# Turning of normed projection tiles moved from two to three tiles behind the products; first head of the dilated stage loaded before the barrier, onto the raw weights' place

## The chip, the cores and the metric

The kernel runs on one core of a Trainium2 chip. A core has five engines, each with its own instruction stream: PE (TensorE, matrix products and transposes, results in PSUM), DVE (VectorE), ACT (ScalarE), POOL (GpSimd) and SP (SyncE, which here issues nearly all DMAs). They meet only at semaphores: an instruction may wait until a counter reaches a value. The metric is device time in microseconds (us) from the first to the last instruction and what lies around it; three executions of the kernel before took 4149.84, 4153.61 and 4157.04 us, the median 4153.61.

## The reference, cut to what matters

The reference is a first block (projections, two attentions, a product, a gate) and then a second block of two layers. What the change touches are the projections of both and the dilated attention of the second:

```python
def rms_norm(x, g):
    y = xf * lax.rsqrt(jnp.mean(xf * xf, axis=-1, keepdims=True) + EPS)
    return (y * g).astype(x.dtype)

# first block
proj = jnp.einsum('bsd,de->bse', xn, w_in[i])
qa, ka, va, za, qb, kb, vb, zb = jnp.split(proj, cuts, axis=-1)
qa = rms_norm(qa.reshape(B, S, H_DIFF, 2, DH_DIFF), q_norm_a[i])   # ka, qb, kb alike
...
# second block, for each of two layers
h = rms_norm_2(x, g_norm_mix[l]) * (1.0 + sc1[:, None]) + sh1[:, None]
q_d, k_d, v_d, cq, ckv, k_rope = jnp.split(h @ w_in[l], cuts, axis=-1)
q_d = rms_norm_2(q_d.reshape(B, S, N_HEADS_DIL, HEAD_DIM), g_q_dil[l])   # k_d alike
o_dil = dilated_attention(q_d, k_d, v_d, positions, slopes)
o_mla = latent_attention(cq, ckv, k_rope, ...)   # norms cq, ckv; q = cq @ w_q_up; kv = ckv @ w_kv_up
```

The sequence has 1024 tokens, the model 1024 columns, the dilated attention 8 heads of width 64, the latent attention 8 heads of 64+32. All is float32: each product is made of three matmuls on a high and a low part of both operands.

## The kernel before, in words

The program is a row of stages with a barrier between most of them. Projection stages are `pj1` (first block) and `pj2` (once per layer of the second). A projection stage is a list of 64 tiles of 128 tokens, worked in one order by all engines. For a tile n with norm, the steps are:

- PE: the product ("dense", L481 to L483, into one of four PSUM banks, n%4), 24 matmuls for a full tile, 6 for a tile of `mq` (queries up from the latents), 3 for one of `mkv` (keys and values up).
- ACT: squares of the product (L759, `SQ`); DVE: their sums (L775, `ss`); POOL: the inverse roots (L849 to L856, `rs`).
- DVE: the normed tile into `QN` (L793; this frees the PSUM bank, semaphore `free`), for the latents and `mq` also a rotation (L2233 to L2237), and then the semaphore `qn` (L800).
- PE: four transposes of `QN` (L700, semaphore `tr`); ACT: the high part out of PSUM (L743, `hi`); DVE: the low part (L809, `lo`); SP: the store of both, or for the latents they stay in SBUF.

Every engine runs one loop over n. In the kernel before PE makes in its turn n the product of tile n and then the transposes of tile n-2; ACT the squares of n and then the high part of n-2; DVE the sums of n, the low part of n-2, then the normed tile of n-1 (in the rounds of two or three tiles below: of the whole round, at its last tile); SP the store of n-3. The product of tile n waits for the normed tile n-4 (`free`). `QN` has three slots, `HI`/`LO` three, and the value buffer `VB` two in `pj2`.

The order of `pj2` is: tiles 0 to 7 latents (kind `lat`, 416 columns); tiles 8 to 23 alternately dilated queries and `mq`; tiles 24 to 39 alternately dilated keys and the other `mq`; tiles 40 to 63 in rounds of dilated values and two `mkv` tiles. In both stages the second half of the input's transposes (L644, 16 in turn 1 and 16 in turn 2) is still made in the loop, ahead of the transposes of QN; what they give is split by DVE (L605), ACT (L612) and POOL (L619).

Weights come in pieces of 128x1024: SP loads one into `RAW` (three slots), ACT makes the high part (L412), POOL the low part (L430), into a ring of six; a plan says in which turn each is split, ahead of the squares on ACT and of the roots on POOL.

After `pj2` each engine goes through a barrier; SP reaches it when all stores have landed. Then the dilated stage: for each head SP loads queries (`QSd`), keys high and low (`KHd`, `KLd`, each twice, for both halves of the partitions) and for every two heads values (`VSd`, `VFS`), in the first head also a table of distances `ND` (8 blocks of 128x688) and `LM`. POOL copies the queries by classes into `QCd` (L1704); PE makes scores (L1485, L1486), DVE adds `ND` and takes the maximum (L1617: unit 0 needs block 0, unit 1 blocks 1 to 3, unit 4 blocks 4 to 7, each of the three with its own semaphore), ACT the exponential.

Of the kernel before, what the change touches and what calls it, by code (L numbers as in the profile page):

```python
# [14 lines left out]
P = 128  # L15
# [41 lines left out]
N_IN1, N_OUT, N_GATE = 32, 8, 10  # L57
ST_SLOTS = 3
EARLY = 4
FIRST_PIECES = N_IN1 + N_OUT + N_GATE  # L60
# [81 lines left out]
def build_program(nc, A, out):  # L142
# [20 lines left out]
    with ExitStack() as ctx:  # L163
# [140 lines left out]
        PTdh, PTdl = sb("PTdh", [P, 2, 6, 512], F32R, c2), sb("PTdl", [P, 2, 6, 512], F32R, c2)  # L304
        VSd, VHLd, OTd = sb("VSd", [P, 2, T, P], c=c2), sb("VHLd", [P, 2, T, P], F32R, c2), sb("OTd", [P, 2, 512], c=c2)
        QSd, KHd, KLd = sb("QSd", [P, 2, S], F32R, c2), sb("KHd", [P, 2, S], F32R, c2), sb("KLd", [P, 2, S], F32R, c2)
        QCd = sb("QCd", [P, 2, T, P], F32R, c2)
        Pd = sb("Pd", [P, 3, DIL_KEYS], c=c2)
# [7 lines left out]
        Pm, VHLm = sb("Pm", [P, 2, S], c=c2), sb("VHLm", [P, 2, T, P], F32R, c2)  # L316
        VSm, OTm = sb("VSm", [P, 2, T, P], c=c2), sb("OTm", [P, 2, 512], c=c2)
        sb("dil_values", [P, 2 * T * P], c=c2)
        QMh, QMl = sb("QMh", [DQ, 2, S], F32R, c2), sb("QMl", [DQ, 2, S], F32R, c2)
        KMh, KMl = sb("KMh", [DQ, 2, S], F32R, c2), sb("KMl", [DQ, 2, S], F32R, c2)  # L320
        PTml = sb("PTml", [P, 2, T, 512], F32R, c2)
        c2.close()
# [354 lines left out]
        def stored(s, m):  # L677

            return (s["st0"], s["st1"], s["st2"])[m % ST_SLOTS]

# [8 lines left out]
        def proj_pe(who, pj):  # L689
# [12 lines left out]

            for n in range(pj.nt + 2):
                if n < pj.nt:
# [13 lines left out]
                if n in (1, 2):  # L718
                    pj.turned.groups(e, KC + 4 * n - 4, KC + 4 * n)
                if n - 2 in pj.tr:  # L720
                    transposes(n - 2)
                if pj.mod and n >= MOD_LAG + 9 and (n - MOD_LAG - 9) % KC == 0 and (n - MOD_LAG - 9) // KC < 6:
# [10 lines left out]
        def proj_act(who, pj):  # L733
# [11 lines left out]

            for n in range(pj.nt + 2):
                if pj.mod and 0 <= n - 3 < N_MOD:
                    pj.mod.load(e, n - 3)
                for piece in pj.plan.splits(n):
                    w_split_high(e, piece)  # L750
                if n in pj.sq:
                    kd, i = pj.kinds[pj.tiles[n][0]], pj.sq[n]
                    e.wait_ge(s["full"], L * pj.nt + n + 1)
                    if i >= 2:
                        e.wait_ge(s["sqf"], L * pj.nsq + i - 1)
                    if kd["kind"] == "z":
                        e.activation(SQ[:, i % 2, :], ps[:, n % 4, :], ACT.Tanh, scale=0.5).then_inc(s["sq"], 1)
                    else:
                        e.activation(SQ[:, i % 2, 0:kd["w"]], ps[:, n % 4, 0:kd["w"]], ACT.Square).then_inc(s["sq"], 1)  # L759
                if n - 2 in pj.tr:  # L760
                    high(n - 2)

        def proj_dve(who, pj):
# [48 lines left out]

            for n in range(pj.nt + 2):
                if n in pj.tr:
                    sums(n)
                if n in pj.vz and n not in pj.tr:
# [12 lines left out]
                    e.drain().then_inc(s["v"], 1)  # L829
                if n - 2 in pj.tr:  # L830
                    low(n - 2)
                for k in pj.normed[n]:
                    normed(k)
# [30 lines left out]
        def proj_sp(who, pj):  # L864
# [7 lines left out]

            for n in range(pj.nt + 3):
                for piece in pj.plan.loads(n):
                    w_load(e, piece)
                if pj.mod and n - MOD_LAG - 12 in (2 * KC, 5 * KC):
                    pj.mod.store_gate(e, (n - MOD_LAG - 12) // KC)
                if n - 1 in pj.vz and n - 1 not in pj.tr:
                    v_store(n - 1)
                if n - 3 in pj.tr:  # L880
                    m = pj.tr[n - 3]
                    j, t = pj.tiles[n - 3]
                    e.wait_ge(s["lo"], L * pj.ntr + m + 1)
                    pj.kinds[j]["store"](e, t, m, stored(s, m))
# [813 lines left out]
        def dil_pool(who, a):  # L1698
# [7 lines left out]

            queries(0)
            for u in range(N_UNITS - T):
                h, t = divmod(u, T)
# [34 lines left out]
        def head_loads(e, a, h):  # L1744
# [12 lines left out]
            if a.kind == "na":  # L1757
# [3 lines left out]
                for a2 in range(2):  # L1761
                    e.dma_start(NAB[64 * a2:64 * a2 + 64, slot, :].rearrange("p (a b) -> p a b", b=GRID_W),
                                NAB_d[h][:, 1 - a2:1 - a2 + NA_E, GRID_W - 1:2 * GRID_W - 1]).then_inc(ld, 16)
            if a.kind == "dil" and h == 0:
                e.dma_start(ND[:, 0, :], ND_d[0]).then_inc(s["nd0"], 16)

        def value_loads(e, a, p):
# [14 lines left out]
        def heads_sp(who, a):  # L1782
            e, s = who.e, a.s
            for h in range(0 if a.kind == "dil" else 1, 8):
                if h >= 2:
                    e.wait_ge(s["full"], a.u0 + 8 * (h - 1))
                head_loads(e, a, h)
                if h % 2 == 0:
                    value_loads(e, a, h // 2)
# [204 lines left out]
        def dil_attention(who, L):  # L1994
            e, key, s = who.e, who.key, AT["dil"]
            if key == "sp":
                e.dma_start(LM[:], A["logstep"]).then_inc(s["pos"], 16)
            if key == "pool":
                e.wait_ge(s["pos"], L * 16 + 64)
            band_heads(who, Heads("dil", L, 1 + 2 * L))  # L2000
# [529 lines left out]
```

## Time and profile before

| what | value |
|---|---|
| median of 3 runs (lowest, highest) | 4153.61 us (4149.84, 4157.04) |
| profiled execution | 4149.27 us, span 4147.5 us |
| mean granted TensorE clock | 0.967 |
| busy: PE, DVE, ACT, POOL | 93%, 51%, 37%, 40% |
| `pj1` | about 38 to 440 us |
| `pj2` of the two layers | about 1065 to 1331 and 2625 to 2888 us |

The profiled execution is one run; its time is 4.3 us below the median. A clock of 1.00 in a stretch is TensorE's upper level (2.4 GHz), 0.50 the lower (1.2 GHz). In a row of the timeline the first number is the start, the second the duration; in brackets stands how long the engine was idle before it and which instruction ended that.

### The profile page before, as it was taken

Reading aid. Unit: us, or ns where it says so; the run is one execution under the profiler, and the core shown is the slowest. Engines: PE = TensorE matmul, PEld = TensorE weight load, DVE = VectorE, ACT = ScalarE, POOL = GpSimd, SP = SyncE. Lnnn points to the kernel's source line nnn. Section 1 sums busy time; section 2 is a strip of 40 time slices with the busy share of each in tenths; the row PEclk is TensorE's granted clock in tenths of the full one; section 3 lists DMA queues with packets and bytes.
Section 4 is the critical chain, followed back from the end, with each engine's and each line's share of the span. In section 5 each row is a group of like instructions: output and inputs, shape, how many; then the busy total and the mean of one; then the engine's idle time right before and its main releaser. Section 6 shows DMA issues by size and latency. Waiting matters only on the chain.

```text
span 4147.5 us, 52773 instructions
## 1 busy us (share of the span) xinstructions
PE 3842.5 (93%) x19336; PEld 3208.6 (77%) x19336; DVE 2110.7 (51%) x3607; ACT 1529.8 (37%) x2777; POOL 1651.6 (40%) x1426
## 2 busy tenths in 40 slices
PE   5999798889798999998999999798999998999999
PEld 4888677767676888877888888676888877888887
DVE  4443587613565767644544532565767643323233
ACT  3221366621432767622111122332766622221221
POOL 4442136531553630036444444553630035444442
PEclk9999899999899999999999999899999999999999
DMA  5775855331245432122323221245432121111111
GB/s 175 213 192 144 162 143 122 76 132 51 99 124 148 123 76 62 31 97 92 102 97 82 92 82 41 99 121 149 125 76 62 36 92 63 56 45 51 51 41 56
DMA packets 285849, 402.33 MB, mean 97 GB/s; under 512 B 43892, under 2 KB 206836, under 8 KB 285044
## 3 DMA queue, kind: packets, MB, share of 16 engines
q1 hardware_dynamic: 278680, 373.79, 32.1%
q10 hardware_dynamic: 6912, 25.17, 2.2%
q8 instruction: 155, 2.54, 0.3%
q14 instruction: 102, 0.84, 0.1%
HBM read 311.60 MB, written 96.45 MB: 98 GB/s over the span
## 4 chain that ended last, share of the span: by engine, by line
PE 70%; issue 11%; POOL 7%; DVE 5%; POOLq 2%; ACT 2%; DVEq 1%; SPq 1%; DMA 1%; ACTq 0%
PE ps L481 6%; PE ps L483 6%; PE ps L482 6%; PE ps L2347 5%; PE ps L2349 5%; PE ps L2348 5%; PE ps L2365 5%; PE ps L2367 5%; PE ps L2366 5%; PE ps L1821 3%; POOL rs L856 2%; POOL WL L430 2%; PE ps L1495 1%; PE ps L1485 1%; PE ps L1486 1%
## 5 line engine op out<-in xcount | busy, mean ns | idle before, releaser
L430 POOL TENSOR_TENSOR WL<-RAW,WH 128x1024 fp32r<-128x1024 f32 x226 | 555.9, 2474 | 733.8 <-ACT WH L412 723.9
L481 PE MATMUL ps<-WH,XTh 128*128 128x512 f32 (+1 forms) x1536 | 617.6, 402 | 57.1 <-POOL WL L430 35.1
L482 PE MATMUL ps<-WH,XTl 128*128 128x512 f32 (+1 forms) x1536 | 604.5, 394 | 0.0
L483 PE MATMUL ps<-WL,XTh 128*128 128x512 f32 (+1 forms) x1536 | 604.5, 394 | 0.0
L412 ACT ACTIVATE WH<-RAW 128x1024 fp32r<-128x1024 f32 x226 | 233.8, 1058 | 792.9 <-PE ps L2367 363.2
L2387 DVE TENSOR_TENSOR X<-ps,X 128x512 f32<-128x512 f32 x512 | 349.3, 689 | 258.6 <-PE ps L2367 257.5
L2365 PE MATMUL ps<-WH,Hh 128*128 128x512 f32 x1024 | 403.3, 394 | 15.0 <-issue 10.9
L2347 PE MATMUL ps<-XTh,WH 128*128 128x512 f32 x1024 | 401.6, 392 | 14.8 <-issue 11.6
L2378 DVE TENSOR_TENSOR MT<-ps,MT 128x512 f32<-128x512 f32 x128 | 88.6, 692 | 625.6 <-ACT MT L2401 620.6
L2366 PE MATMUL ps<-WH,Hl 128*128 128x512 f32 x1024 | 400.3, 391 | 0.0
L2348 PE MATMUL ps<-XTl,WH 128*128 128x512 f32 x1024 | 400.2, 391 | 0.0
L2349 PE MATMUL ps<-XTh,WL 128*128 128x512 f32 x1024 | 400.1, 391 | 0.0
L2367 PE MATMUL ps<-WL,Hh 128*128 128x512 f32 x1024 | 400.1, 391 | 0.0
L481 PEld LDWEIGHTS ps<-WH,XTh 128*128 128x128 f32 x1536 | 296.5, 193 | 123.0 <-issue 57.3
L483 PEld LDWEIGHTS ps<-WL,XTh 128*128 128x128 f32 x1536 | 295.4, 192 | 59.0
L2416 POOL TENSOR_TENSOR Hl<-MT,Hh 128x512 fp32r<-128x512 f32 x128 | 165.5, 1294 | 438.9 <-ACT Hh L2405 438.9
L482 PEld LDWEIGHTS ps<-WH,XTl 128*128 128x128 f32 x1536 | 296.4, 193 | 54.3
L2365 PEld LDWEIGHTS ps<-WH,Hh 128*128 128x128 f32 x1024 | 193.2, 189 | 64.0 <-DVE X L2387 12.8
L2401 ACT ACTIVATE MT<-ps 128x512 f32<-128x512 f32 x128 | 76.4, 597 | 434.7 <-PE ps L2349 429.3
L2347 PEld LDWEIGHTS ps<-XTh,WH 128*128 128x128 f32 x1024 | 193.4, 189 | 56.0 <-issue 16.0
L2367 PEld LDWEIGHTS ps<-WL,Hh 128*128 128x128 f32 x1024 | 193.3, 189 | 40.8
L2349 PEld LDWEIGHTS ps<-XTh,WL 128*128 128x128 f32 x1024 | 193.3, 189 | 40.7
(257 smaller groups left out, 7821.5 us busy)
## 6 DMA issues: line engine op xcount, KB each, us to landing
RAW<-w_all SPq DMA_DIRECT2D x232, 512.0 KB, 3.6
WM<-w_mod ACTq DMA_DIRECT2D x48, 512.0 KB, 4.3
WM<-w_mod SPq DMA_DIRECT2D x48, 512.0 KB, 3.8
X_d<-X SPq DMA_DIRECT2D x2, 4096.0 KB, 12.0
QSd<-QA_d SPq DMA_DIRECT2D x16, 512.0 KB, 3.7
KHd<-KA_d SPq DMA_DIRECT2D x32, 256.0 KB, 5.7
KLd<-KA_d SPq DMA_DIRECT2D x32, 256.0 KB, 6.2
X<-X_d SPq DMA_DIRECT2D x2, 4096.0 KB, 13.0
```

Of the source, the lines that this page charges most:

```text
L412: e.activation(w_high(n), w_raw(n), ACT.Copy).then_inc(w_rounded, 1)
L430: e.tensor_tensor(w_low(n), w_raw(n), w_high(n).bitcast(F32), ALU.subtract).then_inc(w_ready, 1)
L481: e.matmul(bank, a, w, start=(kc == 0), stop=False)
L482: e.matmul(bank, b, w, start=False, stop=False)
L483: j = e.matmul(bank, a, l, start=False, stop=(kc == K - 1))
L2347: e.matmul(bank, w, xh, start=(kc == 0), stop=False)
L2348: e.matmul(bank, w, xl, start=False, stop=False)
L2349: j = e.matmul(bank, l, xh, start=False, stop=(kc == KC - 1))
L2365: e.matmul(bank, Hh[:, half, et, tq], w, start=(et == 0), stop=False)
L2366: e.matmul(bank, Hl[:, half, et, tq], w, start=False, stop=False)
L2367: j = e.matmul(bank, Hh[:, half, et, tq], l, start=False, stop=(et == 1))
L2387: e.tensor_tensor(X[:, t, cs], ps[:, 4 + (step * 16 + k) % (3 if mod else 4), :], X[:, t, cs], ALU.add).then_inc(s["yt"], 1)
```

## The change

A constant `TURN_LAG = 3` takes the place of the 2 in the projections' loops: in turn n PE transposes tile n-3, ACT and DVE take the high and low part of n-3, SP stores n-4; the loops are one turn longer. Nothing else of a tile moves.

In `pj2`, SP's loop gets the loads of the dilated stage's head 0 in turn 50 (of 64), behind a wait that all raw weight pieces of the stage are split and that the stores of queries and keys up to the last key tile have landed. For that the tiles of the dilated stage are laid out anew: slot 0 of queries and keys lies upon `RAW`. The stage after (latent attention) is laid out so that its first head still fits beside the dilated stage's last. After the barrier SP now issues block 0 of `ND`, then `LM`, then the values; and POOL waits for `LM` after its first copies of queries.

```diff
@@ projections, PE (ACT and DVE alike)
-            for n in range(pj.nt + 2):
+            for n in range(pj.nt + TURN_LAG):
...
-                if n - 2 in pj.tr:
-                    transposes(n - 2)
+                if n - TURN_LAG in pj.tr:
+                    transposes(n - TURN_LAG)
@@ projections, SP
-            for n in range(pj.nt + 3):
+            for n in range(pj.nt + TURN_LAG + 1):
                 for piece in pj.plan.loads(n):
                     w_load(e, piece)
+                if pj.s is PJ["pj2"] and n == pj.nt - 14:
+                    e.wait_ge(w_ready, FIRST_PIECES + L * LAYER_PIECES + N_IN2)
+                    last_key = max(m for k, m in pj.tr.items() if pj.tiles[k][0] == 3)
+                    for i in range(ST_SLOTS):
+                        e.wait_ge(stored(s, i), L * 64 * uses(pj.ntr, i) + 64 * uses(last_key + 1, i))
+                    head_loads(e, Heads("dil", L, 1 + 2 * L), 0)
...
-                if n - 3 in pj.tr:
-                    m = pj.tr[n - 3]
+                if n - TURN_LAG - 1 in pj.tr:
+                    m = pj.tr[n - TURN_LAG - 1]
@@ layout
-        QSd, KHd, KLd = sb("QSd", [P, 2, S], F32R, c2), sb("KHd", [P, 2, S], F32R, c2), sb("KLd", [P, 2, S], F32R, c2)
+        QKd = sb("QKd", [P, 2, 3, S], F32R, c2)
+        QSd, KHd, KLd = QKd[:, :, 0, :], QKd[:, :, 1, :], QKd[:, :, 2, :]
@@ dilated stage, SP
-            if a.kind == "dil" and h == 0:
-                e.dma_start(ND[:, 0, :], ND_d[0]).then_inc(s["nd0"], 16)
...
-            for h in range(0 if a.kind == "dil" else 1, 8):
+            if a.kind == "dil":
+                e.dma_start(ND[:, 0, :], ND_d[0]).then_inc(s["nd0"], 16)
+                e.dma_start(LM[:], A["logstep"]).then_inc(s["pos"], 16)
+            for h in range(8):
                 if h >= 2:
                     e.wait_ge(s["full"], a.u0 + 8 * (h - 1))
-                head_loads(e, a, h)
-                if h % 2 == 0:
+                if h >= 1:
+                    head_loads(e, a, h)
+                if h % 2 == 0 and (h >= 1 or a.kind == "dil"):
                     value_loads(e, a, h // 2)
```

On PE at the start of `pj2`, before: the input's last transposes (L644, of `XN`) are followed at once by those of tile 0 (L700, of `QN`), which wait for `qn`, and then by the product of tile 3.

```order
L644 MATMUL ps<-ident,XN 128x128 [waits norm_f]
L644 MATMUL ps<-ident,XN 128x128 x3
L700 MATMUL ps<-ident,QN 128x128 [waits norm_f,pj2_qn]
L700 MATMUL ps<-ident,QN 128x128 x2
L700 MATMUL ps<-ident,QN 32x128
L481 MATMUL ps<-WH,XTh 128x416
L482 MATMUL ps<-WH,XTl 128x416
```

The same place after the change, where the lines count one higher: the input's last transposes and what follows them.

```order
L645 MATMUL ps<-ident,XN 128x128 [waits norm_f]
L645 MATMUL ps<-ident,XN 128x128 x3
L482 MATMUL ps<-WH,XTh 128x416
L483 MATMUL ps<-WH,XTl 128x416
L484 MATMUL ps<-WL,XTh 128x416
```

The product of tile 3 now stands there, and the transposes of tile 0 come behind its 72 matmul rows, ahead of tile 4's product (24 weight steps of three):

```order
L484 MATMUL ps<-WL,XTh 128x416
L701 MATMUL ps<-ident,QN 128x128 [waits norm_f,pj2_qn]
L701 MATMUL ps<-ident,QN 128x128 x2
L701 MATMUL ps<-ident,QN 32x128
L482 MATMUL ps<-WH,XTh 128x416 [waits pj2_free,norm_lo,norm_hi]
```

So one product moved ahead of every wait for `qn`. On SP behind the barrier, before: all loads of head 0 stand ahead of the first block of `ND`.

```order
L1997 DMA LM<-logstep 128x384 [waits pj2_vs0,pj2_st2,pj2_vs1,pj2_st1,pj2_st0,stage_done_act,stage_done_dve,stage_done_pool,stage_done_pe]
L957 DMA QSd<-QA_d 128x1024
L959 DMA KHd<-KA_d 64x1024
L960 DMA KLd<-KA_d 64x1024
L959 DMA KHd<-KA_d 64x1024
L960 DMA KLd<-KA_d 64x1024
L1765 DMA ND<-ND_d 128x688
```

After, these five loads stand inside `pj2`, between the value stores of one round (`VM_d`, tiles 47 and 48) and the next (`VA_d`, tile 49):

```order
L2289 DMA VM_d<-VB 128x256 [waits pj2_v] x2
L964 DMA QKd<-QA_d 128x1024 [waits pj2_st1,pj2_st2,pj2_st0,w_ready]
L966 DMA QKd<-KA_d 64x1024
L967 DMA QKd<-KA_d 64x1024
L966 DMA QKd<-KA_d 64x1024
L967 DMA QKd<-KA_d 64x1024
L925 DMA VA_d<-VB 128x512 [waits pj2_v]
```

The five loads left the row behind the barrier, which now begins with `ND` and `LM`, and stand ahead of a store whose slot of `VB` tile 51 needs.

## Rows read from the trace of the kernel before

**Rows 1.** The page's first row: span and instructions of the profiled execution.
```profile
span 4147.5 us, 52773 instructions
```
**Rows 2.** Waits of PE over the span: waiting line, awaited line, total us, times, longest.
```profile
PE ps L700 <- DVEq L800: 61.7, 19, 10.8
PE ps L1485 <- POOL QCd L1704: 31.6, 2, 15.9
```
**Rows 3.** Timeline of PE, start of pj1: transposes of tiles 0, 1, 2.
```profile
74.08 1.11 PE L700 MATMUL ps<-ident,QN 128*128 128x128 f32 x4 [10.78 <-DVEq L800]
82.49 0.60 PE L700 MATMUL ps<-ident,QN 128*128 128x128 f32 x4
88.41 0.60 PE L700 MATMUL ps<-ident,QN 128*128 128x128 f32 x4
```
**Rows 4.** Timeline of PE, start of the first pj2: transposes; last, product of tile 12.
```profile
1094.87 1.12 PE L700 MATMUL ps<-ident,QN 128*128 128x128 f32 x4 [9.25 <-DVEq L800]
1102.16 0.60 PE L700 MATMUL ps<-ident,QN 128*128 128x128 f32 x4
...
1128.66 1.11 PE L700 MATMUL ps<-ident,QN 128*128 128x128 f32 x4 [4.75 <-DVEq L800]
...
1143.50 1.12 PE L700 MATMUL ps<-ident,QN 128*128 128x128 f32 x4 [4.72 <-DVEq L800]
...
1153.26 0.48 PE L481 MATMUL ps<-WH,XTh 128*128 128x512 f32 x1
```
**Rows 5.** Waits of all engines from 1084 to 1154 us.
```profile
PE ps L700 <- DVEq L800: 19.8, 5, 9.2
...
DVE ss L775 <- ACT SQ L759: 10.4, 7, 3.3
DVE CQl L809 <- ACT HI L743: 7.0, 8, 1.5
```
**Rows 6.** Timeline of DVE and POOL, rotation of latent tile 5.
```profile
1121.45 7.00 POOL L430 TENSOR_TENSOR WL<-RAW,WH 128x1024 fp32r<-128x1024 f32 x3 [0.66 <-ACT WH L412]
1122.23 1.67 DVE L2233 TENSOR_TENSOR RT<-QN,ROC 128x32 f32<-128x32 f32 x1
1123.83 2.37 DVE L2234 TENSOR_TENSOR RT<-QN,ROS 128x32 f32<-128x32 f32 x1
```
**Rows 7.** Stretches: length, busy PE, PEld, DVE, ACT, POOL, PE clock, DMA share, GB/s.
```profile
1102.50:1107.20 4.70, 4.70 (x27) 4.41 (x24) 3.87 (x14) 2.05 (x6) 2.86 (x3) 1.00 0.04 10
1129.40:1137.10 7.70, 7.70 (x26) 6.11 (x25) 3.73 (x12) 1.96 (x5) 3.41 (x3) 0.70 0.45 140
...
1153.30:1158.70 5.40, 5.40 (x26) 4.47 (x25) 3.60 (x10) 0.93 (x2) 3.64 (x4) 1.00 0.56 133
1208.60:1215.80 7.20, 7.20 (x27) 5.73 (x26) 3.37 (x7) 0.68 (x1) 5.97 (x5) 0.76 0.70 193
```
**Rows 8.** Timeline of PE, first pj2: transposes of tiles 23 and 39.
```profile
1208.25 0.64 PE L700 MATMUL ps<-ident,QN 128*96 128x128 f32 x4 [1.94 <-DVEq L800]
...
1270.64 0.64 PE L700 MATMUL ps<-ident,QN 128*96 128x128 f32 x4 [0.93 <-DVEq L800]
```
**Rows 9.** Timeline of all engines, first dilated stage: first load, copy, scores, units 1, 4.
```profile
1336.55 0.34 SPq L1997 DMA_DIRECT2D LM<-logstep  x1
...
1346.01 2.12 POOL L1704 CAST QCd<-QSd 128x512 fp32r<-128x512 f32 x2 [16.71 <-DMA KLd<-KA_d]
...
1347.23 0.77 PE L1485 MATMUL ps<-KHd,QCd 128*128 128x512 f32 x1 [15.91 <-POOL QCd L1704]
...
1353.08 0.87 DVE L1617 CUSTOM_DVE_ANT_0 Pd<-ps,ND 128x688 f32<-128x688 f32 x1 [2.99 <-DMA ND<-ND_d]
...
1362.98 0.88 DVE L1617 CUSTOM_DVE_ANT_0 Pd<-ps,ND 128x688 f32<-128x688 f32 x1 [3.18 <-issue]
```
**Rows 10.** DMA from 1336 to 1364 us: SP's queue: packets, MB, share of 16 engines.
```profile
q1 hardware_dynamic: 4192, 7.14, 91.2%
```
**Rows 11.** Timeline of DVE: copy of value tile 46 into VB.
```profile
1286.31 0.69 DVE L820 COPY VB<-ps 128x512 f32<-128x512 f32 x1 [1.48 <-DMA VM_d<-VB]
```

More of the change, by code:

```diff
@@ L58 @@
 ST_SLOTS = 3
+TURN_LAG = 3
 EARLY = 4
@@ L304, in build_program @@
         PTdh, PTdl = sb("PTdh", [P, 2, 6, 512], F32R, c2), sb("PTdl", [P, 2, 6, 512], F32R, c2)
-        VSd, VHLd, OTd = sb("VSd", [P, 2, T, P], c=c2), sb("VHLd", [P, 2, T, P], F32R, c2), sb("OTd", [P, 2, 512], c=c2)
-        QSd, KHd, KLd = sb("QSd", [P, 2, S], F32R, c2), sb("KHd", [P, 2, S], F32R, c2), sb("KLd", [P, 2, S], F32R, c2)
-        QCd = sb("QCd", [P, 2, T, P], F32R, c2)
+        VSd, QCd = sb("VSd", [P, 2, T, P], c=c2), sb("QCd", [P, 2, T, P], F32R, c2)
+        QKd = sb("QKd", [P, 2, 3, S], F32R, c2)
+        QSd, KHd, KLd = QKd[:, :, 0, :], QKd[:, :, 1, :], QKd[:, :, 2, :]
+        VHLd, OTd = sb("VHLd", [P, 2, T, P], F32R, c2), sb("OTd", [P, 2, 512], c=c2)
         Pd = sb("Pd", [P, 3, DIL_KEYS], c=c2)
@@ L316, in build_program @@
         Pm, VHLm = sb("Pm", [P, 2, S], c=c2), sb("VHLm", [P, 2, T, P], F32R, c2)
[L317 to L321, printed above, removed]
+        VSm, KMl = sb("VSm", [P, 2, T, P], c=c2), sb("KMl", [DQ, 2, S], F32R, c2)
+        QKm = sb("QKm", [DQ, 2, 3, S], F32R, c2)
+        QMh, QMl, KMh = QKm[:, :, 0, :], QKm[:, :, 1, :], QKm[:, :, 2, :]
+        OTm, PTml = sb("OTm", [P, 2, 512], c=c2), sb("PTml", [P, 2, T, 512], F32R, c2)
         c2.close()
@@ L744, in high @@
                 i.then_inc(s["hi"], 1)
-            for n in range(pj.nt + 2):
+            for n in range(pj.nt + TURN_LAG):
                 if pj.mod and 0 <= n - 3 < N_MOD:
@@ L759, in proj_act @@
                         e.activation(SQ[:, i % 2, 0:kd["w"]], ps[:, n % 4, 0:kd["w"]], ACT.Square).then_inc(s["sq"], 1)
-                if n - 2 in pj.tr:
-                    high(n - 2)
+                if n - TURN_LAG in pj.tr:
+                    high(n - TURN_LAG)
         def proj_dve(who, pj):
@@ L811, in low @@
                 j.then_inc(s["lo"], 1)
-            for n in range(pj.nt + 2):
+            for n in range(pj.nt + TURN_LAG):
                 if n in pj.tr:
@@ L829, in proj_dve @@
                     e.drain().then_inc(s["v"], 1)
-                if n - 2 in pj.tr:
-                    low(n - 2)
-                for k in pj.normed[n]:
+                if n - TURN_LAG in pj.tr:
+                    low(n - TURN_LAG)
+                for k in pj.normed.get(n, ()):
                     normed(k)
@@ L879, in proj_sp @@
                     v_store(n - 1)
-                if n - 3 in pj.tr:
-                    m = pj.tr[n - 3]
-                    j, t = pj.tiles[n - 3]
+                if n - TURN_LAG - 1 in pj.tr:
+                    m = pj.tr[n - TURN_LAG - 1]
+                    j, t = pj.tiles[n - TURN_LAG - 1]
                     e.wait_ge(s["lo"], L * pj.ntr + m + 1)
@@ L1707, in dil_pool @@
             queries(0)
+            e.wait_ge(s["pos"], a.run * 16 + 64)
             for u in range(N_UNITS - T):
@@ L1994, in dil_attention @@
         def dil_attention(who, L):
[L1995 to L1999, printed above, removed]
             band_heads(who, Heads("dil", L, 1 + 2 * L))
```

## The prediction

> **What bounds the kernel now.** I read the waits of PE first, then PE's timeline where they lie, then what DVE and POOL did in them, and last the DMA behind the second block's projections. The span is 4147.5 us [rows 1]. Over it PE waited 61.7 us before transposes of `QN` for `qn`, in 19 places, and 31.6 in two places for POOL's first copy of queries [rows 2]. The reader is to see that the 61.7 is not spread: 10.78 at the start of `pj1` [rows 3], 19.8 at the start of the first `pj2` in five waits [rows 5], the three long ones in [rows 4], and 1.94 and 0.93 at its tiles 23 and 39 [rows 8]. With the same again in the other layer this makes 10.8 + 2 x 22.7 = 56.2; the remaining 5.5 lie at the ends of the two stages. Everywhere else in the projections PE already has something to do, so there a longer lag gives nothing.
>
> A wait costs more than itself: a full tile's product takes 5.4 at clock 1.00 (2.4 GHz) but 7.70 at a mean clock of 0.70 behind the wait of 4.75, and 7.2 behind the one of 1.94 [rows 7].
>
> **pj1.** PE ends the input's transposes at 74.08 - 10.78 = 63.30. Now the product of tile 3 stands there (5.4), and its inputs, the first half of the tokens, are ready. Tile 0's `qn` hangs on DVE, ACT and POOL finishing the second half's split and on the roots, none of which PE delays: the transposes come at 74.1 again. Behind them stands tile 4's product where tile 3's was. From there PE is one tile ahead, 88.41 - 82.49 = 5.9 [rows 3]. The rest of the wait, 5 us, stays, and I let the clock fall behind it as before, since it also fell behind the shorter waits. If it did not, tile 4 would take its 5.9 in place of 82.49 - 74.08 = 8.4: 2.5 more. I take **5.9**.
>
> **Start of pj2.** The wait began at 1094.87 - 9.25 = 1085.6 [rows 4]; tile 3's product (4.7, [rows 7]) goes into it, 4.6 stay. From 1094.87 tile 4's product stands in the place of tile 3's, at the same low clock, and PE is one latent tile ahead, 5.1 (4.7 and 0.4 for the transposes, the 5.9 of `pj1` less its product). The next two waits, 19.8 - 9.25 - 4.75 - 4.72 = 1.1 together, go, since a whole tile lies between. So tile 7's product ends 6.2 before 1128.66 - 4.75, at 1117.7.
>
> The wait of 4.75 is DVE's: each of the rotation's instructions ran until one of POOL's three splits of weights ended (1.67 and 2.37 long, against 7.00 for the three) [rows 6]. This is not removed, it moves with the tiles: tile 5's `qn` comes at about 1128.6 - 6.2, half a us later for DVE's own chain: 1122.9. PE needs it only after tile 8's product, 1117.7 + 0.4 + 5.4 = 1123.5: no wait.
>
> What is late next is tile 6. From 1122.9 DVE does a tile's work, 3.9 of it busy (first stretch of [rows 7]), and its rotation meets one more split (7.00/3 = 2.3, part of it already in the 3.9): I take 5.5, so `qn` at 1128.4. PE has made tile 9, a quarter tile (1.3), by 1125.2 and waits 3.2. Then again 0.8 for slow transposes, 7.2 for tile 10 at a low clock, 0.4, 1.3 and 0.4: tile 12's product begins at 1138.5, against 1153.26 with one more tile turned (0.4). Gain **14.4**. Bounds: if the wait of 3.2 and both falls of the clock stay away, 14.4 + 3.2 + 1.8 + 1.8 = 21; if tile 6 and 7 are held by two more splits each, 14.4 - 4.7 = 9.7.
>
> **Inside pj2.** At tile 23 the wait of 1.94 goes, and with it the slow product behind it, 7.2 - 5.4 = 1.8; at tile 39 the 0.93, without a slow product. Both waits are shorter than the tile now put in between, so all **4.6** go; at worst half does. In the rounds of values and `mkv` the low part of a round's last tile now stands ahead of the normed ones on DVE, 0.7 us; PE needs these only behind the next product of 5.4, which hides it. At the stage's end the same 0.7 stands where DVE waited for the roots; I leave the 2 to 3 us there as they are, within 0.5 either way.
>
> **The dilated stage's start.** SP passes the barrier at 1336.55, PE's first scores come at 1347.23, having waited for the copy, it for the last keys [rows 9]. With head 0 there already, scores begin about 1338 (barrier, half of the copies' 2.12, an issue). But DVE's unit 1 waited for blocks 1 to 3 of `ND` until 1353.08 and unit 4 for the last until 1362.98 [rows 9], and the queue is full all the way: 7.14 MB with the 16 engines at 91% of 28 us [rows 10]. So what counts is not the 9.3 us of the first scores but the bytes taken out of the row: 0.52 + 4 x 0.26 = 1.57 MB of 7.14, in the 26.4 us from 1336.55 to 1362.98: 5.8. Keys fill half the partitions and run slower than the mean, so I take **6.0** for units 1 and 4 and all behind them. Bounds: 3 if `ND` is held by its own issue, 9.3 if not by the queue at all.
>
> The loads themselves go to turn 50: 1.57 MB at 7.14/26.4 = 0.27 MB per us take 5.8 us beside products that need no DMA. SP's wait there is for splits used since tile 40 and for stores eleven turns old, so it stands still for nothing. Queued behind are the stores of tile 49 and on; the rival below prices that.
>
> **Sum.** 5.9 + 2 x (14.4 + 4.6 + 6.0) = 55.9 us. From the profiled execution (span 4147.5, and 1.8 around it) that gives 4093.4, from the median, 4.3 higher, 4097.7. I say **4095**.
>
> **Rivals.**
> First, PE gains more: the clock holds behind the shorter waits and tile 6 is not late: 2.5 + 2 x 6.6 = 15.7 more, 4079. For it: the wait of 1.94 cost less than that of 4.75. Against: all waits above 4 were followed by slow transposes [rows 3, 4]. 15%.
>
> Second, DVE takes PE's place at the start of `pj2`: of the 17.4 us that DVE stood idle for PE and ACT there [rows 5] only half can be used, because rotation after rotation runs into a split. Then 8.7 in place of 14.4, and 3 at the dilated start: 17 less, 4112. For it: [rows 6]. Against: only tile 5 met three splits. The Trainium skill ("SBUF — State Buffer", "SBUF: two separate sides") says that VectorE and GpSimd lock a shared pair of ports for a whole instruction, and whoever comes second stands still. By that rule each rotation could cost a whole split more, whatever PE does, and the start would be this rival's; the trace agrees on the lock and shows it at some tiles only. 15%.
>
> Third, the change does half: SP is late at turn 50, or the loads only change places with others in the queue, so the dilated start gains nothing: 55.9 - 12 = 43.9, 4107. Against: nothing else is large in that queue then. 7%.
>
> Fourth, slower: the two slots of `VB`. The copy of tile 46 already waited 1.48 for a value store [rows 11], and a round uses three slots. If stores come later by x in every round (the low part ahead of the normed tiles, more in SP's row), DVE's round grows by x over PE's. A normed `mkv` tile is needed only behind the next full product, so 5.4 are hidden once per layer, and then each of the 8 rounds costs x: 8x - 5.4. Two layers of that outweigh 55.9 where x is over 4.2. The order on DVE gives 0.7, which is under the 5.4 for all rounds together. The five loads ahead of tile 49's store give 5.8, but in one round. The Trainium skill ("DMA: Bandwidth & Descriptors", "Queues, rings and completion order") says that each DMA engine consumes the descriptors of a ring in order; by it tile 49's store lands up to 5.8 late, and at worst, with nothing hidden, the sum loses 2 x 5.8, to 4107. Without the rule the loads cost nothing; no row here shows a store behind such loads. Slower on the whole: 3%.
>
> **How the numbers follow.** The forecast, 4085 to 4106, has 60%; the rivals 15, 15, 7 and 3. The range 4078 to 4114 leaves out the ends of the first two and the fourth, under 2 in 10. A difference under 0.2%, 8 us, can't be told from none in this kernel. All cases but the fourth lie over 30 us below; for terms that I don't see I keep 3% for no change: faster 0.94, same 0.03, slower 0.03.
>
> **What would show it.** PE's waits for `qn` fall from 61.7 to about 5 + 2 x (4.6 + 3.2 + 2.5) = 26; tile 3's product stands ahead of the first transposes; in `pj2` one wait of about 3 before tile 6's in place of the two of 4.7; none at tile 23. Scores of the dilated stage begin some 2 us behind the barrier, unit 1 about 10, still waiting for `ND`. Wrong it would be if the waits came back as waits for `free`, for weight pieces (tile 8's last two can come late by 1 us, inside the wait that follows), or for `VM_d` stores.

## The result, and the profile after

The changed kernel took 4113.51 us (median of four, 4105.68 to 4117.83) against 4153.32 for the kernel before in the same comparison: ratio 0.9907, 95% interval 0.9895 to 0.9919. That is 39.8 us faster, where 4095 had been forecast, about 58 faster. The profiled execution is the fastest of the four (span 4103.9, 43.6 under [rows 1]).

First the waits of PE over the whole span: waiting line, awaited line, total us, times, longest.

```profile
PE ps L482 <- POOL WL L431: 41.1, 17, 15.3
PE ps L701 <- DVEq L801: 30.1, 9, 5.4
PE ps L1492 <- POOL QCd L1711: 13.4, 2, 6.8
```

The 61.7 us before transposes of `QN` are 30.1, the 31.6 before the first scores 13.4 [rows 2]; waits for weight pieces grew from 35.8 to 41.1. Where the 30.1 lie is seen in PE's timeline; the columns are those of [rows 3, 4, 8]:

```profile
75.16 1.12 PE L701 MATMUL ps<-ident,QN 128*128 128x128 f32 x4 [5.42 <-DVEq L801]
...
1088.74 1.12 PE L701 MATMUL ps<-ident,QN 128*128 128x128 f32 x4 [4.77 <-DVEq L801]
...
1121.95 0.66 PE L701 MATMUL ps<-ident,QN 128*128 128x128 f32 x4 [1.98 <-DVEq L801]
...
1181.42 0.56 PE L482 MATMUL ps<-WH,XTh 128*128 128x512 f32 x1 [2.41 <-POOL WL L431]
...
1253.31 0.60 PE L701 MATMUL ps<-ident,QN 128*64 128x128 f32 x4
...
1281.29 1.06 PE L701 MATMUL ps<-ident,QN 128*64 128x128 f32 x4 [3.50 <-DVEq L801]
...
1310.07 0.63 PE L701 MATMUL ps<-ident,QN 128*64 128x128 f32 x4 [3.13 <-DVEq L801]
1311.12 0.80 PE L701 MATMUL ps<-ident,QN 128*64 128x128 f32 x4 [0.43 <-DVEq L801]
```

The waits of 10.78 and 9.25 are 5.42 and 4.77; the two of 4.7, which stood at tiles 5 and 7, are gone, and one of 1.98 stands at tile 6; those at tiles 23 and 39 are gone, but the product of tile 24 waits 2.41 for its last weight piece (0.61 before). New is 3.50 in the middle of the rounds of values and `mkv` (3.70 in the other layer), where the kernel before never waited. Behind it stand DVE and SP's queue:

```profile
1274.08 0.59 SPq L925 DMA_DIRECT2D VA_d<-VB  x1
...
1277.54 4.15 SPq L2289 DMA_DIRECT2D VM_d<-VB  x2
1280.76 0.42 DVE L797 COPY VB<-ps 128x256 f32<-128x256 f32 x1 [3.85 <-DMA VA_d<-VB]
```

Tile 49's value store is issued at 1274.08, right behind the last early load, and tile 51's copy, which shares its slot of `VB`, waits for it until 1280.76. The table of the DMA issues from 1272 to 1280 us (tile, queue, count, KB each, median us from issue to landing) has it at 6.7 us:

```profile
VA_d<-VB SPq DMA_DIRECT2D x1, 256.0 KB, 6.7
```

and from 1282 to 1300 us, with no loads about, at 2.0:

```profile
VA_d<-VB SPq DMA_DIRECT2D x3, 256.0 KB, 2.0
```

Last the dilated stage's start, all engines, answering to [rows 9]:

```profile
1317.20 0.33 SPq L1790 DMA_DIRECT2D ND<-ND_d  x1
...
1318.50 0.77 PE L1492 MATMUL ps<-QKd,QCd 128*128 128x512 f32 x1 [6.58 <-POOL QCd L1711]
...
1328.32 0.88 DVE L1624 CUSTOM_DVE_ANT_0 Pd<-ps,ND 128x688 f32<-128x688 f32 x1 [6.11 <-DMA ND<-ND_d]
...
1339.19 0.87 DVE L1624 CUSTOM_DVE_ANT_0 Pd<-ps,ND 128x688 f32<-128x688 f32 x1 [4.14 <-PE ps L1493]
```

Counted from SP's first load behind the barrier, scores come after 1.3 us (10.7 before), unit 1 after 11.1 (16.5), unit 4 after 22.0 (26.4).

Put in the terms of the prediction, each stretch read from its first and last row in the two profiles:

| stretch | forecast gain | first layer | second layer |
|---|---|---|---|
| `pj1` (tile 0's transposes in `pj2` earlier by) | 5.9 | 6.1 | |
| tile 0's to the first `mkv` tile's transposes | 14.4 + 4.6 = 19.0 | 17.8 | 20.1 |
| from there to the stage's last transposes | 0 | -4.6 | -5.9 |
| barrier to unit 4 of the dilated stage | 6.0 | 4.4 | 6.2 |

The sum is 44.1, and the span shrank by 43.6. One row is wrong in sign, the third: the rounds and the stage's end grew from 54.05 and 53.62 us to 58.61 and 59.55. The experiments are about it.

### The profile page after: what moved, and what is told of

It reads as the page before. It is cut to its first block, busy times and chain, and to the rows that moved or that the text cites. A ratio compares the mean times of both kernels' runs of the same rounds, so it can differ in the third digit from the quotient of the medians.

```text
span 4103.9 us, 52777 instructions
## 1 busy us (share of the span) xinstructions
PE 3839.1 (94%) x19336; PEld 3204.6 (78%) x19336; DVE 2103.0 (51%) x3607; ACT 1527.2 (37%) x2777; POOL 1653.7 (40%) x1426
## 4 chain that ended last, share of the span: by engine, by line
PE 70%; issue 9%; POOL 6%; DVE 6%; POOLq 2%; ACT 2%; DMA 2%; DVEq 1%; SPq 1%; ACTq 0%
PE ps L482 6%; PE ps L484 6%; PE ps L483 6%; PE ps L2351 5%; PE ps L2353 5%; PE ps L2352 5%; PE ps L2369 5%; PE ps L2371 5%; PE ps L2370 5%; PE ps L1830 3%; POOL WL L431 2%; POOL rs L857 2%; PE ps L1502 2%; PE ps L1492 2%; PE ps L1493 2%
## 5 line engine op out<-in xcount | busy, mean ns | idle before, releaser
L2369 PE MATMUL ps<-WH,Hh 128*128 128x512 f32 x1024 | 403.0, 394 | 15.9 <-issue 11.7
```

Source lines behind the costliest of these rows:

```text
L2369: e.matmul(bank, Hh[:, half, et, tq], w, start=(et == 0), stop=False)
```

## The experiments

Each kernel's median is given with the ratio to the kernel before, run beside it on the same chip; the chips differ from one experiment to another, so medians a few us apart are compared by these ratios or by rows. "Rounds" is the stretch of the third row of the table in both layers.

**The lag alone.** Head 0's loads go back behind the barrier, ahead of `ND`, as in the kernel before.

```diff
-                if pj.s is PJ["pj2"] and n == pj.nt - 14:
-                    ...
-                    head_loads(e, Heads("dil", L, 1 + 2 * L), 0)
@@ heads_sp
-                if h >= 1:
+                if h >= 1 or a.kind == "dil":
                     head_loads(e, a, h)
```

> The lag of three tiles alone; head 0 of the dilated stage is loaded behind the barrier again. Theory A: the early loads cost, in the round they stand in, nearly what they give behind the barrier. In the profile after, the transposes of tiles 46 and 48's round, 1276.48 to 1289.21, stood 12.7 us apart where a round takes 7.73, so 5.0 per layer are lost; the dilated start gained 4.7 and 5.4. Then here every round takes 7.7, no wait of 3.5 stands before a transpose of an mkv tile, the first scores come about 10 us behind the barrier as before, and the time is that of the changed kernel within 4 us (4110 to 4118). Rival B: the lag itself made the slow round (low parts ahead of normed tiles), and the loads give their 10 to 12: the wait stays at one round, and the time is about 4124.

4119.87 us, ratio 0.9915 (0.9894 to 0.9937). Neither theory held. The wait of 3.5 is gone, but the rounds still take 57.5 and 55.9, because PE now waits at the stage's end, 6.33 and 5.09, where the kernel before waits 2.38 in both layers. DVE's and SP's rows in this kernel, and the end:

```profile
1259.71 0.69 DVE L821 COPY VB<-ps 128x512 f32<-128x512 f32 x1 [4.53 <-DMA VM_d<-VB]
...
1270.97 0.41 DVE L797 COPY VB<-ps 128x256 f32<-128x256 f32 x1
1271.51 0.62 SPq L2280 DMA_DIRECT2D KM_d<-LO  x1
...
1272.18 1.07 SPq L2284 DMA_DIRECT2D VM_d<-VB  x2
...
1275.54 0.69 DVE L821 COPY VB<-ps 128x512 f32<-128x512 f32 x1 [3.10 <-DMA VM_d<-VB]
...
1307.34 0.69 DVE L821 COPY VB<-ps 128x512 f32<-128x512 f32 x1 [3.39 <-DMA VM_d<-VB]
...
1311.50 2.11 PE L701 MATMUL ps<-ident,QN 128*64 128x128 f32 x8 [6.33 <-DVEq L801]
...
2804.82 0.69 DVE L821 COPY VB<-ps 128x512 f32<-128x512 f32 x1 [4.08 <-DMA VM_d<-VB]
...
2851.24 0.69 DVE L821 COPY VB<-ps 128x512 f32<-128x512 f32 x1 [2.56 <-DMA VM_d<-VB]
```

The value copies from 1259.71 to 1307.34 are six rounds apart: 7.9 us a round, and 7.7 in the other layer (2804.82 to 2851.24), where PE's round takes 7.73. So DVE has no slack. The first of these copies is already late, since it waits 4.53 (4.08) for a store of `VM_d`, and DVE can't work that off. Counted from the first `mkv` tile's transposes and set against the kernel with three value slots below, the first copy is 4.1 (3.7) us late and the last 5.3 (3.7). Inside the rounds PE waits 0.20 for it at most; behind the last tile no product is left, and the stage's end pays. The same place in the kernel before:

```profile
1279.33 0.69 DVE L820 COPY VB<-ps 128x512 f32<-128x512 f32 x1 [3.15 <-DMA VM_d<-VB]
...
1286.31 0.69 DVE L820 COPY VB<-ps 128x512 f32<-128x512 f32 x1 [1.48 <-DMA VM_d<-VB]
...
1290.08 0.41 DVE L796 COPY VB<-ps 128x256 f32<-128x256 f32 x1
1290.66 1.64 SPq L2285 DMA_DIRECT2D VM_d<-VB  x2
...
1293.27 0.69 DVE L820 COPY VB<-ps 128x512 f32<-128x512 f32 x1 [1.46 <-DMA VM_d<-VB]
```

There the first copy is late as well (3.15, and 3.62 in the other layer), but DVE's rounds run in 6.96 to 6.99, and after three or four rounds the copy waits for PE again. The store went out 0.17 behind the copy's end (1290.49). With the lag it goes out 0.8 behind (1271.38 to 1272.18), because four stores of `KM_d` stand before it on SP, and their low parts now come one sum later on DVE.

**The loads alone.** `TURN_LAG = 2`, the rest as changed.

```diff
-TURN_LAG = 3
+TURN_LAG = 2
```

> The early loads alone; the lag is two tiles as before. Theory A: the stores behind the loads are late here as well; one round is long by 4 to 6 us, the dilated start earlier by about 5, so the time is that of the kernel before within 3 us (4150 to 4156). Rival B (the loads cost nothing): 10 to 12 us faster, 4142.

4144.21 us, ratio 0.9977 (0.9967 to 0.9986): 8.6 faster, nearly rival B. DVE's copy waits 3.63 for `VA_d` here too, but PE only 0.81 (1.00 in the other layer), and the rounds take 54.6 and 54.9. So the late store is mostly hidden where the rounds have slack (6.97 here in the rounds next to it); with the lag it is not.

**The loads in another queue.** The same five loads, issued by ACT in turn 50 behind the same waits.

```diff
@@ proj_act (and out of proj_sp)
+                if pj.s is PJ["pj2"] and n == pj.nt - 14:
+                    ...
+                    head_loads(e, Heads("dil", L, 1 + 2 * L), 0)
                 for piece in pj.plan.splits(n):
                     w_split_high(e, piece)
```

> The changed kernel with head 0's five loads issued by ACT in the same turn behind the same waits, so in another queue than the stores. If the order of one queue makes the store late (theory A), tile 49's store now passes the loads and lands within some 2 us of its issue; the wait of 3.5 goes, and the time falls by about 8 to 10, to 4104, less 0 to 3 for five issues on ACT (0.6 us each, beside PE). If the 16 shared engines make it late (rival C), the store is late by about as much as now, 3 to 5 us, and the time stays at 4113.

4111.69 us, ratio 0.9896 (0.9869 to 0.9923): as the changed kernel. Its DMA issues from 1262 to 1268 us:

```profile
VA_d<-VB SPq DMA_DIRECT2D x1, 256.0 KB, 8.1
```

The store lands 8.1 us after its issue though no load stands ahead of it in its queue; PE waits 3.70 (3.88 in the other layer). So a queue of its own does not help (rival C). The trace shows what the 16 shared engines did. The store was issued at 1264.54. From 1264.6 to 1267.5 us only the loads' queue moved packets (queue: packets, MB, share of 16 engines), so no earlier store was in the way:

```profile
q10 hardware_dynamic: 190, 0.66, 93.8%
```

and from 1268 to 1270 us both queues did, with the store's in q1:

```profile
q10 hardware_dynamic: 127, 0.40, 73.2%
q1 hardware_dynamic: 96, 0.18, 26.0%
```

The store started late, and then moved less than half of what the loads moved. Why it started late is not shown.

**Three value slots.** The same 1024 columns cut into 512 for the dilated values and 2 x 256 for the two `mkv` tiles.

```diff
-                self.vb, self.vslots = (VB1, 4) if name == "pj1" else (VB, 2)
+                self.vb, self.vslots = (VB1, 4) if name == "pj1" else (VB, 3)
...
+            return pj.vb[:, i, :] if pj.vslots == 4 else (VB[:, 0, :], VB[:, 1, 0:256], VB[:, 1, 256:512])[i]
```

> The changed kernel with three slots for values in the same space (one of 512 columns for the dilated values, two of 256 for the two mkv tiles of a round). Theory A says that the copy of tile 51 waited for the store of tile 49, which stood behind the loads, because both have one slot. Now tile 51 has the slot of tile 48, stored before the loads; tile 49's slot is wanted again a round later, by tile 52. So the wait of 3.5 at one round falls under 1, the round takes 7.7 to 9, and the time falls by 2 x 4 to 5: 4104. Also DVE's waits of 2.5 for value stores in every round vanish, at no gain, since PE does not wait for them. Rival C: the loads take the DMA engines from all stores, or the stores of KM_d hold the HI and LO slots, and the wait comes back one step later: less than 3 us of gain, 4111 or more.

4096.99 us, ratio 0.9863 (0.9841 to 0.9884). The rounds take 53.2 in both layers with no wait inside, and the end is as before:

```profile
1301.38 2.11 PE L705 MATMUL ps<-ident,QN 128*64 128x128 f32 x8 [2.38 <-DVEq L805]
```

DVE still waits for tile 49's store, at tile 52's copy, but PE does not:

```profile
1275.19 0.69 DVE L825 COPY VB<-ps 128x512 f32<-128x512 f32 x1 [4.33 <-DMA VA_d<-VB]
```

The gain of 16.5 by the medians (10.6 between the two profiled executions) is more than the 8 to 10 expected: the slip of the rounds went too, and neither layer of this profile has the wait of 1.98 at tile 6 (more on that at the end).

**The order on SP.** The lag alone again, but SP issues a round's `VM_d` stores ahead of the store of `KM_d`.

```diff
+                for k in pj.normed.get(n - 1, ()):
+                    if k in pj.vz:
+                        v_store(k)
                 if n - TURN_LAG - 1 in pj.tr:
                     ...
                     pj.kinds[j]["store"](e, t, m, stored(s, m))
-                for k in pj.normed.get(n - 1, ()):
-                    if k in pj.vz:
-                        v_store(k)
```

> The lag alone (as in the first run: loads behind the barrier, two value slots), but SP issues the value stores of a round's mkv tiles ahead of the store of KM_d that stood before them. In the lag-alone run the first store of VM_d was issued 0.8 us behind the copy (1272.18 against 1271.38), in the kernel before 0.17 (1290.66 against 1290.49); DVE's round took 8.0 us against PE's 7.73, it fell behind and PE paid 6.33 and 5.09 at the two stage ends, where 2.4 had been. Theory F: this place in SP's row makes DVE's round longer than PE's. Then DVE's round falls to 7.73 (kept by PE), the wait at the stage ends to 2.4 to 3, and the time by 2 x 3 from 4119.9 to about 4114. Rival G: the landing of the store itself is slower (3.3 against 2.6 us) whatever stands ahead of it: the wait at the ends stays over 5 and the time at 4120.

4111.38 us, ratio 0.9909 (0.9894 to 0.9924). The medians lie 8.5 us under the lag alone, 5.9 when each is set against the kernel before beside it, and the intervals of the two ratios overlap, so the time alone does not decide; the rows do, and theory F holds in them:

```profile
1257.15 0.69 DVE L821 COPY VB<-ps 128x512 f32<-128x512 f32 x1 [2.48 <-DMA VM_d<-VB]
...
1263.18 0.69 DVE L821 COPY VB<-ps 128x512 f32<-128x512 f32 x1 [0.91 <-DMA VM_d<-VB]
...
1266.93 0.41 DVE L797 COPY VB<-ps 128x256 f32<-128x256 f32 x1
1267.50 1.38 SPq L2284 DMA_DIRECT2D VM_d<-VB  x2
...
1270.58 0.69 DVE L821 COPY VB<-ps 128x512 f32<-128x512 f32 x1 [2.19 <-PE ps L484]
...
1278.32 0.69 DVE L821 COPY VB<-ps 128x512 f32<-128x512 f32 x1 [2.19 <-PE ps L484]
...
1306.64 0.63 PE L701 MATMUL ps<-ident,QN 128*64 128x128 f32 x4 [2.38 <-DVEq L801]
```

A round of DVE can now run in 6.03 (1257.15 to 1263.18), which works off the late start at once. The store goes out 0.16 behind the copy's end, and from 1270.58 on the value copies wait no longer for a store but for PE, 7.74 apart. The rounds take 53.2 in both layers (57.5 and 55.9 with the lag alone, 54.05 and 53.62 before).

**Order and loads together, and the loads spread.** The changed kernel with this order; and the same with one of the five loads in each of turns 50, 53, 56, 59 and 62.

```diff
+                if pj.s is PJ["pj2"] and n in range(pj.nt - 14, pj.nt, 3):
+                    ...
+                    part_load(e, a, (n - pj.nt + 14) // 3)
```

> The changed kernel (two value slots, early loads) with the value stores ahead of KM_d's on SP, nothing else. With the order mended the rounds have slack again (DVE's round 7.0 against PE's 7.73), but tile 49's store still lands some 5 us late behind the loads, in whatever queue these stand. So one wait of 2 to 3.5 stays in that round, the stage ends wait 2.4, and the time is 4104 to 4109, some 5 under the changed kernel. Rival: with slack in the rounds the late store is hidden, the wait is under 1 and the time 4101.

> As the run before, but the five loads go one to a round (turns 50, 53, 56, 59, 62) in place of all in turn 50. Each puts 0.26 MB, about 1 us, ahead of a value store. If a round's slack of 0.7 us and PE's lead hide a delay of 1 us each, no wait over 0.5 is left in the rounds and the time is 4098 to 4101. If the delays add up along the rounds, the stage end waits 4 to 5 in place of 2.4 and the time is that of the loads in one turn.

4105.93 us, ratio 0.9885 (0.9867 to 0.9902), and 4102.42, ratio 0.9879 (0.9862 to 0.9897). In the first the store is as late as ever, but most of it is hidden:

```profile
1278.90 0.42 DVE L797 COPY VB<-ps 128x256 f32<-128x256 f32 x1 [4.52 <-DMA VA_d<-VB]
1279.42 0.63 PE L701 MATMUL ps<-ident,QN 128*64 128x128 f32 x4 [0.73 <-DVEq L801]
```

The rounds take 53.7 and 54.0. Spread, no wait is left, and they take 53.2 in both layers. The medians lie 3.5 apart with ranges that overlap, so that step is read from the rows alone.

**The split ahead of the roots.** POOL makes the split of turn 23 before tile 22's roots.

```diff
-                for piece in pj.plan.splits(n):
+                for piece in [] if n == early else pj.plan.splits(n):
                     w_split_low(e, piece)
+                for piece in pj.plan.splits(n + 1) if n + 1 == early else []:
+                    w_split_low(e, piece)
                 if n in pj.tr:
                     roots(n)
```

> The changed kernel with POOL's split of the keys' last weight piece moved ahead of the roots of tile 22 (it stood behind them). In the trace after, tile 24's product waited 2.41 and 1.80 for this split, which ran at 1179.03, behind the roots of 1176.74, though its high part was ready at 1176.96. Theory: this is the wait of tile 23 come back in another shape. Then the wait falls under 0.5, tile 24's product is no longer slow (about 1), and the time falls by 2 x 3 = 6, to about 4107. Rival: the roots of tile 22, now 2.3 later, hold the normed tiles and PE waits for them at the transposes of tile 22 or 23 instead: less than 2 us of gain, 4112 or more.

4112.02 us, ratio 0.9905 (0.9888 to 0.9922): nothing gained, the rival. Tile 24 no longer waits, but PE does at the transposes behind, 0.45 and then:

```profile
1200.24 0.66 PE L701 MATMUL ps<-ident,QN 128*128 128x128 f32 x4 [1.37 <-DVEq L801]
```

**`ND` ahead of head 1.** Blocks 4 to 7 are issued ahead of head 1's loads; and, in the last kernel below, blocks 1 to 3 also ahead of the values.

```diff
-                if a.kind == "dil" and h < 2:
-                    for t in range(ND_FIRST[h + 1], ND_FIRST[h + 2]):
+                if a.kind == "dil" and h == 0:
+                    for t in range(ND_FIRST[1], ND_FIRST[3]):
...
```

> The changed kernel with blocks 4 to 7 of ND issued ahead of head 1's loads (1.57 MB) behind the barrier. Theory D: the bytes ahead in the queue set when unit 4 starts (0.27 MB per us: 5.8 us for head 1), so unit 4's maximum, now 22.0 and 19.7 us behind the barrier, is freed of its wait and comes at the pace of the units, about 17 to 18; unit 1 stays at 11.1 and 10.0, since what stands ahead of it is the same. Gain 2 x 2 to 4, time 4106. Rival E: unit 4 waits for the scores and not for ND (in the trace after its wait ends with PE): then unit 4 does not move, and the time stays at 4113, or head 1's later loads are late for unit 8 and it grows.

4103.61 us, ratio 0.9891 (0.9876 to 0.9906). Unit 4 waits 0.98 where it waited 4.14, so theory D has the cause, but it comes 20.3 and 19.1 us behind the barrier, not 17 to 18, since unit 1 came later here (12.6 and 11.4; 10.0 to 13.7 in the kernels whose code behind the barrier is that of the changed one). From the barrier to the next layer's first transposes and to the end of the span the profile has 1310.6 and 1246.3 in place of 1312.3 and 1248.7, 4.1 less in all. The medians say 9.9, or 6.8 when each is set against the kernel before beside it; the rest is not in these rows.

**All together.** Three kernels: lag, loads, three slots, the split ahead of the roots and `ND` ahead of head 1; the order on SP in place of that split; and this with `ND` 1 to 3 ahead of the values (the "first kernel of this call" in its expectation is the second of the three).

> Lag of three, early loads, three value slots, the split ahead of the roots, and ND ahead of head 1's loads together. Three value slots alone gave 4097. If the two other edits are worth what is expected of them alone (6 and 6) and don't touch one another, 4085 to 4090; if they only shift waits, 4095 to 4098.

> Lag of three and early loads, with three value slots, value stores ahead of KM_d's, and ND ahead of head 1's loads; without the split ahead of the roots, which gave nothing. If the slots alone already take the whole price of the rounds, the order on SP adds nothing and the time is that of the combination run before, 4091, within 4. If the split ahead of the roots had cost something in that combination, 4087.

> The first kernel of this call, with blocks 1 to 3 of ND ahead of the values of heads 0 and 1 (about 1 MB, 3.6 us at 0.27 MB per us). By the bytes ahead of it, unit 1 comes at about 7.5 us behind the barrier in place of 11, and all behind it 3 earlier: 2 x 3 = 6 less than the first kernel of this call, about 4085. Rival: the values then are late for POOL's low parts and the first products with values, and the time stays at 4091.

4091.13 us (0.9856, 0.9842 to 0.9871), 4093.15 (0.9857, 0.9840 to 0.9873) and 4090.78 (0.9854, 0.9838 to 0.9870): the slots alone already take the price of the rounds (52.7 to 53.2). In the last, unit 1 waits 2.69 for `ND` in place of 7.72:

```profile
1321.58 0.88 DVE L1628 CUSTOM_DVE_ANT_0 Pd<-ps,ND 128x688 f32<-128x688 f32 x1 [2.69 <-DMA ND<-ND_d]
```

Unit 4 comes 15.4 and 15.9 behind the barrier (19.6 and 19.9 without), about 8 us in the rows, 6.9 by the stretches from the barriers on; the medians show 2.4 of it, within their ranges. All three beat both kernels.

## Why the prediction was right or wrong

**`pj1`, right.** 6.1 for 5.9. The wait fell to 5.42, as worked out. The 6.1 is good to some 2 us only: in the other profiled kernels with the lag tile 0's transposes in `pj2` come between 1087.6 and 1091.4, in the two with the lag of two at 1093.97 and 1094.87.

**Start of `pj2` and inside it, right in the sum (19.0 against 17.8 and 20.1), not in the parts.** The wait that stays at tile 0 came out (4.77 for 4.6), tile 5 needed no wait, and tile 6 is late next: 1.98 for 3.2 in the first layer, none in the second, and no slow product of 1.8 behind it in either; so the start, up to tile 12's product as in the prediction, gave 16.9 and 17.7, more than 14.4. In nearly all other profiled kernels with the lag the wait at tile 6 stands in both layers (see the end), and the second layer gives some 17.2 in place of 20.1. The 4.6 "inside `pj2`" failed at tile 23. Its 1.94 went, but a wait of 2.41 (1.80) for a weight piece stands at tile 24, since POOL's roots of tile 22, which now come later against PE, delay the split behind them. In the kernel before, the same piece cost 0.61 (0.65):

```profile
1203.14 0.50 PE L481 MATMUL ps<-WH,XTh 128*128 128x512 f32 x1 [0.61 <-POOL WL L430]
```

The run with the split moved shows that this time has no free place: it comes back as 0.45 and 1.37.

**Rounds and stage's end, the step that failed.** The prediction priced the low part ahead of the normed tiles at 0.7 and said that "PE needs these only behind the next product of 5.4, which hides it", and left the end "within 0.5 either way". What failed is that it looked at one round and at DVE's order alone. The runs showed a loop through DVE, SP and a store: value copy, low parts, four `KM_d` issues, `VM_d` store, landing, next value copy. The lag lengthened it from 6.96, which has slack beneath PE's 7.73, to 7.9 and 7.7, which has none. So the late first copy, which the kernel before works off in some rounds, stays late to the end. Inside the rounds the next product does hide it, but behind the last tile there is none: PE's wait at the end grew from 2.38 to 6.33 and 5.09, and the rounds by 3.5 and 2.3 us per layer by the lag alone. Rival four had the right place. But by its 8x - 5.4 the 0 to 0.2 us that a round is too long would cost nothing: it took the 5.4 as whole at the start of the rounds and as there at their end. With DVE some 4 us late already, the early loads' late store has little left to hide behind: it cost PE 0.8 with a lag of two, 3.5 with three, 0.73 with three and SP's order mended.

The ring rule that the prediction weighed (the Trainium skill, "DMA: Bandwidth & Descriptors", "Queues, rings and completion order") gave the delay well, up to 5.8 against 6.7 - 2.0 = 4.7. But the order in one ring is not needed for it, since the store was as late from another queue (8.1). The same section says that an engine takes turns between the queues it has work for, packet by packet. The trace of that run agrees from the point where the store's packets move, with 96 of its queue between 127 of the loads'. Turns about equal in number were not equal shares, though: 0.18 MB against 0.40.

**Dilated start, right in the cause, somewhat high in the size.** 4.4 and 6.2 for 6.0, by the bytes taken out of the row, and not the 9.4 of the scores. The 6.2 was lucky: over the seven profiled kernels with this code behind the barrier unit 4 comes after 19.7 to 24.6 us, 22.0 on the mean, and over the three with the old code after 25.9 to 28.1, 26.8 on the mean, so the gain is 4.7 per layer. The rate was misread too: the 7.14 MB of [rows 10] were moved in 28 us, not in 26.4, so it is 0.255 MB per us and not 0.27. The runs with `ND` moved confirm that the bytes ahead set the units: unit 1 came 4.4 and 4.8 earlier when about 1 MB was taken from before it (3.9 by the rate of [rows 10]).

**The size.** Forecast 55.9 less the rounds' 10.5 is 45.4, against 44.1 by the stretches. The medians' 39.8 are less than the 43.6 of the two profiled spans, because the profiled execution of the changed kernel lies 7.8 us under its median and that of the kernel before 4.1.

Of the rivals, the second (4112) came nearest in time but not in cause: the start of `pj2` gave more than forecast, and not half of it. Nor was it the third, "half" (4107): the dilated start did gain, and the loads alone gave 8.6.

## What to carry to other kernels

When an order changes by one turn, price every loop that goes through a shared slot and a store (copy, issue, landing, next copy) against the round of the engine that bounds, over all rounds: a loop with 0.8 us of slack that turns into one with none cannot work off a late start any more; it shows no wait inside the stage, and the end pays. Cover that hides a delay once is not there any more when such a loop has used it up, so two edits that are each nearly hidden can cost more together. A wait that goes at one tile should be looked for again at the next resource, here a weight piece, before its gain is booked.

## What the runs showed of the hardware

Of DVE's four small instructions of a rotation each took 0.16 to 0.19 us alone, and up to 2.4 where it ran into one of POOL's splits of weights: it then ended with that split. In the first rows below, POOL's three splits take 7.08 together, so they end at about 1112.05, 1114.4 and 1116.8; three of DVE's instructions end at 1112.13, 1114.47 and 1116.80. Whether tile 6's wait is there (2.1 us at tile 12's product, 2.9 with what follows up to the first `mkv` tile: 164.6 against 161.6) is decided by next to nothing in this. POOL and DVE in the changed kernel, during the rotation of tile 5, the one ahead:

```profile
1109.69 7.08 POOL L431 TENSOR_TENSOR WL<-RAW,WH 128x1024 fp32r<-128x1024 f32 x3
1110.37 1.76 DVE L2237 TENSOR_TENSOR RT<-QN,ROC 128x32 f32<-128x32 f32 x1
1112.05 2.42 DVE L2238 TENSOR_TENSOR RT<-QN,ROS 128x32 f32<-128x32 f32 x1
1114.56 2.24 DVE L2240 TENSOR_TENSOR QN<-RT 128x16 f32<-128x16 f32 x1
```

and the same place in the kernel with three value slots, whose code up to here is alike:

```profile
1109.64 7.16 POOL L431 TENSOR_TENSOR WL<-RAW,WH 128x1024 fp32r<-128x1024 f32 x3
1110.31 1.75 DVE L2241 TENSOR_TENSOR RT<-QN,ROC 128x32 f32<-128x32 f32 x1
1111.99 0.18 DVE L2242 TENSOR_TENSOR RT<-QN,ROS 128x32 f32<-128x32 f32 x1
1112.25 2.21 DVE L2244 TENSOR_TENSOR QN<-RT 128x16 f32<-128x16 f32 x1
```

Against three splits in a row DVE's four instructions were held three times in one and twice in the other, though the first of them starts 0.68 and 0.67 behind the splits: 2.3 us hang on less than these rows can show. Held three times, DVE comes to the next rotation when POOL's next split already runs, and is held once more (1.73); held twice, it comes ahead of that split. In the twelve profiled kernels with the lag of three, each with two layers, it was three times in 21 of 24 cases, always with a wait of 1.96 to 2.01 at tile 6, and twice in the other three, always without. So one execution can be up to about 6 us faster or slower by this alone; that it is part of why one kernel's runs lie up to 12 us apart is likely, but each kernel has one profile only, so it is not shown.
